# Expert weights in three rotating pairs of buffers, and loops of six experts, in a two-layer mixture-of-experts kernel

**Profile.** How to read it: one execution, slowest core, us unless ns; L and a number is a source line. 1 busy time by engine, 2 the same in 40 slices (tenths; PEclk the granted TensorE clock), 3 DMA queues, 4 the chain that set the end, 5 groups by cost and what they waited for, 6 DMA issues and landing times.

```text
span 2620.7 us, 45378 instructions
## 1 busy us (share of the span) xinstructions
PE 2419.4 (92%) x19002; PEld 1432.0 (55%) x19003; DVE 1023.3 (39%) x2380; ACT 502.6 (19%) x999; POOL 231.7 (9%) x392
## 2 busy tenths in 40 slices
PE   6999999999999989999999999999999898887775
PEld 2455545454444467777766455577677454444442
DVE  1226545366575342222222333435656521111112
ACT  2123222222231111110010212223222111111111
POOL 3000001000000011111111200000001011111111
PEclk8999999999999999999999999999999899999997
DMA  9111118233344389999999832133567699999993
GB/s 308 65 65 65 49 64 312 99 123 105 100 136 126 143 321 402 410 408 389 387 387 356 297 113 69 60 113 96 182 189 225 253 381 412 414 416 409 412 389 135
DMA packets 152027, 614.87 MB, mean 235 GB/s; under 512 B 16241, under 2 KB 20881, under 8 KB 135345
## 3 DMA queue, kind: packets, MB, share of 16 engines
q1 hardware_dynamic: 127234, 558.01, 56.2%
q0 software_dynamic: 24688, 55.41, 6.7%
HBM read 596.41 MB, written 42.11 MB: 244 GB/s over the span
## 4 chain that ended last, share of the span: by engine, by line
PE 67%; DMA 22%; DVE 6%; issue 2%; ACT 1%; POOL 0%; SPq 0%; DVEq 0%; POOLq 0%; ACTq 0%
DMA ring<-in_e_down_dram 21%; PE bank L1504 12%; PE bank L1358 11%; PE bank L1348 7%; PE bank L1773 6%; PE bank L1517 5%; PE score_banks L1790 4%; PE score_banks L1810 3%; PE bank L1675 2%; PE score_banks L1553 2%; PE turned_banks L1563 2%; PE bank L1577 2%; PE score_banks L1795 2%; PE bank L1766 2%; PE bank L1682 1%
## 5 line engine op out<-in xcount | busy, mean ns | idle before, releaser
L1504 PE MATMUL bank<-HT,ring 128*128 128x512 f32 (+1 forms) x1024 | 340.4, 487 | 0.8 <-ACT scr L1048 0.4
L1358 PE MATMUL bank<-ring,HT 128*128 128x512 f32 (+1 forms) x800 | 295.4, 526 | 0.0
L1773 PE MATMUL bank<-scr,ring 128*64 128x80 f32 x7936 | 282.8, 233 | 5.9 <-issue 4.8
L1773 PEld LDWEIGHTS bank<-scr,ring 128*64 128x64 f32 x7936 | 276.8, 137 | 19.8 <-issue 19.8
L1766 PE MATMUL bank<-ring,scr 128*64 128x256 f32 x1984 | 230.3, 386 | 39.5 <-DMA ring<-in_e_gate_dram 19.3
L1504 PEld LDWEIGHTS bank<-HT,ring 128*128 128x128 f32 x1024 | 190.7, 190 | 123.5 <-issue 111.2
L1358 PEld LDWEIGHTS bank<-ring,HT 128*128 128x128 f32 x800 | 149.4, 190 | 132.4 <-issue 126.4
L1766 PEld LDWEIGHTS bank<-ring,scr 128*64 128x64 f32 x1984 | 140.8, 138 | 131.7 <-DMA ring<-in_e_gate_dram 36.8
L1348 PE MATMUL bank<-HT,ring 128*128 128x512 f32 (+1 forms) x512 | 196.5, 542 | 1.8 <-ACT HT L1048 1.8
L1810 PE MATMUL score_banks<-ring,scr 128*64 128x512 f32 x512 | 134.6, 674 | 40.1 <-DMA ring<-in_e_down_dram 38.4
L1348 PEld LDWEIGHTS bank<-HT,ring 128*128 128x128 f32 x512 | 97.4, 192 | 92.6 <-issue 89.1
(11 more groups left out here) (292 smaller groups left out, 2690.2 us busy)
## 6 DMA issues: line engine op xcount, KB each, us to landing
ring<-in_e_down_dram SPq DMA_DIRECT2D x64, 2048.0 KB, 26.6
ring<-in_e_up_dram SPq DMA_DIRECT2D x62, 2048.0 KB, 27.9
ring<-in_e_gate_dram SPq DMA_DIRECT2D x62, 2048.0 KB, 27.5
ring<-in_w_in_dram SPq DMA_DIRECT2D x34, 2048.0 KB, 7.9
ring<-in_w_mod_dram SPq DMA_DIRECT2D x32, 1024.0 KB, 5.2
ring<-in_w_mod_dram SPq DMA_DIRECT2D x8, 2048.0 KB, 15.9
ys<-consts POOLq DMA_DIRECT2D x1, 10240.0 KB, 37.2
ring<-in_w_branch_dram SPq DMA_DIRECT2D x4, 2048.0 KB, 7.9
```

The costliest lines, as they stand in the source:

```text
L1358: m = pe.matmul(bank[:, 0:width], HT[:, k, t * P:t * P + P], w[:, k, 0:width], start=k == 0, stop=k == KT_D - 1)
L1504: m = pe.matmul(bank[:, 0:NQ], w[:, k, (ft % 4) * P:(ft % 4) * P + P], HT[:, k, 0:NQ], start=k == 0, stop=k == KT_D - 1)
L1773: m = pe.matmul(ps[bank][rows_, f * cap:f * cap + cap], w[:, k, f * P + hf * HALF:f * P + hf * HALF + HALF], XTv[:, k, :], start=k == 0, s ...
```

**Timings so far.**

| | before |
|---|---|
| time, median of 3 runs (lowest to highest) | 2620.55 us (2620.08 to 2621.15) |
| profiled execution: its own time, span | 2622.3 us, 2620.7 us |
| mean granted TensorE clock | 0.973 |
| PE, DVE, ACT, POOL busy | 92%, 39%, 19%, 9% of the span |
| chain that ended last | PE 67%, DMA 22% (e_down 21%), DVE 6%, issue 2% |
| DMA | 614.87 MB, mean 235 GB/s |
| queue "q8 instruction" | 72 packets, 1.18 MB |
| e_gate, e_up, e_down loads | 62, 62, 64 into the ring, 27.5, 27.9, 26.6 us from issue to landing |

**Computes.**

```python
def moe_ffn(t, w_router, router_bias, e_gate, e_up, e_down):
    scores = jax.nn.sigmoid((t @ w_router).astype(jnp.float32))
    ...                       # each token picks 2 of 32 experts; tokens are sorted by expert
    def expert_block(args):
        xb, e = args
        hmid = jax.nn.silu(xb @ e_gate[e]) * (xb @ e_up[e])
        return hmid @ e_down[e]
    ys = lax.map(expert_block, (xs, blk_e)).reshape(cap, D)
    ...                       # the two outputs of a token are weighted, added and put back
def reference(...):
    for l in range(DEPTH):
        ...                   # modulated norm, token mixer, residual
        f = moe_ffn(tokens, w_router, router_bias, e_gate[l], e_up[l], e_down[l])
        x = x + ga2 * f[:B * S].reshape(B, S, D)
        ...
    return rms_norm(x, final_g)
```

**Change tried.** The gate and up weights of expert e go to pair e % 3, where pairs 0 and 1 are the ring's slots 0, 1 and 3, 4, and pair 2 is the spare pair. Down weights still alternate between slots 2 and 5. The spare pair is first filled with expert 2, at the place where expert 29 was loaded. Gate and up of expert e + 3 are loaded once expert e has used its pair (e + 2 before); each is followed in the queue by the down weights of e + 2. TensorE's loop and the queue's loop take six experts in a turn: in TensorE six experts stand before the loop, four turns of six are in it, and two follow; the queue has four turns and five experts behind them. VectorE's, ScalarE's and GpSimd's code stays. The first weight blocks of layer 1's mixer go to other slots.

```diff
@@ constants
-APART = EXPERTS - 3
+APART = 2
...
-            user = [(-2, (s, v) if l else None) for s, v in ((g_full, done), (u_full, done), (y_full, 2 * done - 2),
-                                                         (g_full, done - 1), (u_full, done - 1))]
+            user = [(-2, (s, v) if l else None) for s, v in ((g_full, done - 1), (u_full, done - 1), (y_full, 2 * done - 2),
+                                                         (g_full, done), (u_full, done))]
...
-                add_block((l, "mod", n), kview(w_mod, at, at + 512), 512, "mod_p", n + 1, (3, 4, 2, 0)[n])
+                add_block((l, "mod", n), kview(w_mod, at, at + 512), 512, "mod_p", n + 1, ((0, 1, 2, 3) if l else (3, 4, 2, 0))[n])
...
-                used[slot] += EXPERTS // 2 - (1 if slot in (3, 4) else 0)
+                used[slot] += EXPERTS // 2 if slot % 3 == 2 else (EXPERTS + 1) // 3
...
-                def load_hidden(after, e, par):
-
-                    sp.wait_ge(g_full, eb + after + 1)
-                    load_expert(0, e, par)
-                    sp.wait_ge(u_full, eb + after + 1)
-                    load_expert(1, e, par)
+                def load_spare(c, e):
+
+                    src = ins[("e_gate", "e_up")[c]][l, e:e + 1] if isinstance(e, int) else ins[("e_gate", "e_up")[c]][l, bass.ds(e, 1)]
+                    sp.dma_start((APART_GATE, APART_UP)[c], src.rearrange("a (p k) n -> p (a k) n", p=P)
+                                 ).then_inc((apart_gate_loaded, apart_up_loaded)[c], 16)
+
+                def load_hidden(after, e, pair):
+
+                    for c in range(2):
+                        sp.wait_ge((g_full, u_full)[c], eb + after + 1)
+                        if pair < 2:
+                            load_expert(c, e, pair)
+                        else:
+                            load_spare(c, e)
 
                 def load_down(after, e, par):
 
                     sp.wait_ge(y_full, 2 * (eb + after + 1))
                     load_expert(2, e, par)
 
-                if not TILED[l]:
-                    with sp.Fori(1, EXPERTS // 2 - 2) as i:
-                        for j in range(2):
-                            load_hidden(2 * i + j - 2, 2 * i + j, j)
-                            load_down(2 * i + j - 2, 2 * i + j, j)
-                    load_hidden(APART - 3, APART - 1, 0)
-                    load_down(APART - 3, APART - 1, 0)
-                    load_hidden(APART - 2, APART + 1, 1)
-                    load_down(APART - 2, APART, 1)
-                    load_hidden(APART - 1, APART + 2, 0)
-                else:
-                    load_hidden(0, 2, 0)
-                    with sp.Fori(1, EXPERTS // 2 - 2) as i:
-                        for j in range(2):
-                            load_hidden(2 * i + j - 1, 2 * i + j + 1, 1 - j)
-                            load_down(2 * i + j - 2, 2 * i + j, j)
-                    load_hidden(APART - 2, APART + 1, 1)
-                    load_down(APART - 3, APART - 1, 0)
-                    load_hidden(APART - 1, APART + 2, 0)
-                    load_down(APART - 2, APART, 1)
-                load_down(APART - 1, APART + 1, 0)
-                load_down(APART, APART + 2, 1)
+                with sp.Fori(0, 4) as i:
+                    for m in range(6):
+                        load_hidden(6 * i + m, 6 * i + m + 3, m % 3)
+                        load_down(6 * i + m, 6 * i + m + 2, m % 2)
+                for e in range(24, EXPERTS - 3):
+                    load_hidden(e, e + 3, e % 3)
+                    load_down(e, e + 2, e % 2)
+                load_down(EXPERTS - 3, EXPERTS - 1, 1)
...
-                def hidden_weights(i, j, c):
-
-                    e = 2 * i + j if isinstance(i, int) else 0
-                    if e == APART:
-                        pe.wait_ge((apart_gate_loaded, apart_up_loaded)[c], 16 * (l + 1))
-                        return (APART_GATE, APART_UP)[c]
-                    if e == APART + 1:
-                        return expert_weights(pe, l, 3 + c, EXPERTS // 2 - 2, 512)
-                    if e == APART + 2:
-                        return expert_weights(pe, l, c, EXPERTS // 2 - 1, 512)
-                    return expert_weights(pe, l, 3 * j + c, i, 512)
+                def hidden_weights(i, m, c):
+
+                    pair, at = m % 3, 2 * i + m // 3
+                    if pair < 2:
+                        return expert_weights(pe, l, 3 * pair + c, at, 512)
+                    pe.wait_ge((apart_gate_loaded, apart_up_loaded)[c], 16 * ((EXPERTS // 3) * l + 1) + 16 * at)
+                    return (APART_GATE, APART_UP)[c]
+
+                def down_weights(i, m):
+
+                    return expert_weights(pe, l, 3 * (m % 2) + 2, 3 * i + m // 2, D)
 
                 def gathered_turn(j, arrived_, n):
 
                     wait_alone(pe, (xe_full[j], arrived_), (xt_ready, n))
                     turn_tokens(j, cap).then_inc(xt_full, 1)
 
-                def expert(i, j, next_too):
-
-                    n = eb + 2 * i + j + 1
+                def expert(i, m, next_too):
+
+                    n = eb + 6 * i + m + 1
                     pe.wait_ge(xt_full, n)
                     pe.sem_inc(xe_used, 1)
                     pe.wait_ge(xt_ready, n + 1)
-                    hidden(2, hidden_weights(i, j, 0)).then_inc(g_full, 1)
-                    hidden(3, hidden_weights(i, j, 1)).then_inc(u_full, 1)
+                    hidden(2, hidden_weights(i, m, 0)).then_inc(g_full, 1)
+                    hidden(3, hidden_weights(i, m, 1)).then_inc(u_full, 1)
                     if next_too:
-                        gathered_turn(1 - j, 8 * eb + 16 * (i + j) + 16, n + 1)
-                    w = expert_weights(pe, l, 3 * j + 2, i, D)
+                        gathered_turn((m + 1) % 2, 8 * eb + 48 * i + 16 * ((m + 1) // 2) + 16, n + 1)
+                    w = down_weights(i, m)
                     pe.wait_ge(hid_ready, n + 1)
                     pe.wait_ge(y_done, n)
-                    down_held(w, j)
-
-                def tiled(i, j, before, after):
-
-                    n = eb + 2 * i + j + 1
+                    down_held(w, m % 2)
+
+                def tiled(i, m, after):
+
+                    n = eb + 6 * i + m + 1
+                    before = not isinstance(i, int) or 6 * i + m > 0
                     pe.wait_ge(xt_full, n)
                     pe.sem_inc(xe_used, 1)
                     pe.wait_ge(xt_ready, n + 1)
                     pe.wait_ge(sg_ready, n - 1)
-                    hidden(2, hidden_weights(i, j, 0)).then_inc(g_full, 1)
+                    hidden(2, hidden_weights(i, m, 0)).then_inc(g_full, 1)
                     pe.wait_ge(hid_ready, n)
                     if before:
-                        turn_hidden(1 - j).then_inc(ht_full, 1)
-                    hidden(3, hidden_weights(i, j, 1)).then_inc(u_full, 1)
+                        turn_hidden((m + 1) % 2).then_inc(ht_full, 1)
+                    hidden(3, hidden_weights(i, m, 1)).then_inc(u_full, 1)
                     if after:
-                        gathered_turn(1 - j, 8 * eb + 16 * (i + j) + 16, n + 1)
+                        gathered_turn((m + 1) % 2, 8 * eb + 48 * i + 16 * ((m + 1) // 2) + 16, n + 1)
                     if before:
-                        tiled_down(i - 1 + j, 1 - j, n - 1)
-
-                def tiled_down(i, j, n):
-
-                    w = expert_weights(pe, l, 3 * j + 2, i, D)
+                        tiled_down(down_weights(i, m - 1) if m else down_weights(i - 1, 5), n - 1)
+
+                def tiled_down(w, n):
+
                     pe.wait_ge(ht_ready, n - eb)
                     pe.wait_ge(y_done, n)
                     down_tiled(w).then_inc(y_full, 2)
 
                 gathered_turn(0, 8 * eb + 16, eb + 1)
+                one = tiled if TILED[l] else expert
+                for m in range(6):
+                    one(0, m, True)
+                with pe.Fori(1, EXPERTS // 6) as i:
+                    for m in range(6):
+                        one(i, m, True)
+                for m in range(2):
+                    one(EXPERTS // 6, m, m == 0)
                 if TILED[l]:
-                    tiled(0, 0, False, True)
-                    with pe.Fori(0, EXPERTS // 2 - 2) as i:
-                        tiled(i, 1, True, True)
-                        tiled(i + 1, 0, True, True)
-                    tiled(EXPERTS // 2 - 2, 1, True, True)
-                    tiled(EXPERTS // 2 - 1, 0, True, True)
-                    tiled(EXPERTS // 2 - 1, 1, True, False)
                     pe.wait_ge(hid_ready, eb + EXPERTS + 1)
                     turn_hidden(1).then_inc(ht_full, 1)
-                    tiled_down(EXPERTS // 2 - 1, 1, eb + EXPERTS)
-                else:
-                    with pe.Fori(0, EXPERTS // 2 - 2) as i:
-                        for j in range(2):
-                            expert(i, j, True)
-                    for j in range(2):
```

(4 more changed lines are left out.)

**Forecast.** Layer 0's experts were taken as bound nearly equally by TensorE and the weight stream, layer 1's by weights. Layer 0 +20 us and layer 1 -10 us gave 2630 us, range 2606 to 2652.

**Effect.** Run time went up by 1.1%.

The change made the kernel slower: 2655.04 us (2646.97 to 2656.24, 4 runs) against 2620.85 us before (2620.08 to 2629.71, 4 runs). The recorded ratio of the two kernels is 1.0111, with a 95% interval of 1.0095 to 1.0127; the two medians alone give 1.0130, so the loss is known to some 5 us only, about 29 by the one and 34 by the other. The profiled execution took 2655.15 us, its span is 2653.6 us, 32.9 us more than before's 2620.7.

The account below looks back on a forecast made before the run.

Parts of the forecast that it names:

- the mechanism: Layer 0's TensorE loop body grows from two experts to six, 3,744 matmuls and weight loads; if not resident, all 32 experts pay fetch stalls.
- 20 us lost in layer 0: Layer 0's expert stage: 16 us lost, perhaps 25 where fetches land behind the weight stream; entered in the sum as +20.
- 10 us gained in layer 1: Layer 1's expert stage: the final dry stretch of the weight stream goes, 10 us less.
- slack there hides the fetches: Layer 1's loop body is under a third of layer 0's, and slack in that layer hides its fetches.
- 35 us between the jumps: Layer 0's expert stage: fetch gaps for all 32 experts, about 35 us against some 7 now.
- 3 x 4 = 12: Layer 0's TensorE loop: three jumps back of perhaps 4 us, entered as 12 us.
- the forecast's sum of 495 + 35 + 12 = 542 us: Layer 0's experts: TensorE alone needs 542 us from 946 on, ending at 1488 instead of 1472.
- a lead of two loads: Spare pair, filled early, is used as expert 2: TensorE runs up to two 2 MB loads ahead, 10 us at 410 GB/s.
- the dry stretch at the stage's end: End of layer 1's experts: stream at 162 GB/s while TensorE still works off four experts; its removal gives 10 us.
- The strongest way to the other side: Fetches stay hidden in the longer body, both layers gain 10 us, kernel takes 2601 us; faster by over 0.2% had 0.24.
- The waits for down weights in layer 0: Layer 0, 1000 to 1400 us: the lead removes most of 15.1 us of waits and the slow matmuls behind them.

**Why the prediction was right, and where it was not.**

The prediction said 2630 us, slower than before, in a range of 2606 to 2652; 2655.04 us was measured, 3 us above the range's end. The direction and the mechanism were right; the loss, 10 us forecast, was 29 us by the recorded ratio and 34 us by the medians. The forecast added 20 us lost in layer 0 to 10 us gained in layer 1; about 30 were lost in the one and none gained in the other.

**The main cause, stated outright.** Layer 0's loop of six experts, 3,744 matmuls and weight loads in a body, is fetched from memory in every turn, and TensorE stands still in part of the fetches. The kernel before with nothing changed but this body (and eight experts in place of four behind the loop) took 2662.0 us against 2622.9, a ratio of 1.0153, at least the whole loss of the change; the change with layer 0 put back, loop, buffers and loads, took 2625.9 us, 1.0009. In the change's trace TensorE stood for 44.8 us in layer 0's experts with nothing to wait for that the profile shows, against 6.3 before, and the instruction queue moved 88 packets there against 16; 16 packets for the six copies of an expert's code there make some 85 for 32 experts. The forecast named this mechanism, and it is right. It also said that layer 1, with a body under a third as long, would lose nothing by its code, since slack there hides the fetches. It lost nothing, but there was nothing to hide: its body of 1,080 was not fetched again, with no packet from 2295 to 2560 us.

**Its size: 16 to 25 us of loss forecast for layer 0, 30.0 measured.** The account of the stage, from the two traces: free-running TensorE needs 32 x 15.48 = 495.4 us in both. Before took 528.1, so 32.7 more: 15.1 of weight waits, 6.3 of code gaps (stops with no wait that the profile shows), and a rest of 11.3 for slower matmuls, start and end. The change took 558.1, so 62.7 more: no weight waits, 44.8 of code gaps, 17.9 of the rest. The difference is -15.1 + 38.5 + 6.6 = 30.0. The gaps were forecast at 35 us between the jumps and 3 x 4 = 12 at the loop's three jumps back, 47 in all; 28.6 and 16.2 us were measured, 44.8 in all, so the close sum is in part luck. The mis-sized term is the rest: the forecast's sum of 495 + 35 + 12 = 542 us put it at nothing and was then set against before's time, which has 11.3 us of it. The 6.6 us more go with the granted clock, which was 0.63, 0.50 and 0.50 behind the three jumps, so that 63 matmuls took 3.73, 4.52 and 4.52 us for 2.2, 6.1 us in sum.

**The step that failed: 10 us gained in layer 1.** The forecast took a lead of two loads, which the spare pair gives when it is filled early and used already for expert 2, as time, and said that the dry stretch at the stage's end goes. Layer 1's experts took 493.9 us after and 492.9 before. The stage is bound by the stream of weights, so a lead is no time in itself: the bytes are the same and eight loads are issued before the stage begins in both, so only the stretches count in which the stream runs dry. The end got fuller, by 2.5 MB or 6.0 us, though its last 30 us stayed dry; but the new order puts gate and up of expert e + 4 behind the wait for expert e's down product, and the start moved 3.1 MB less, 7.6 us. With layer 0 as before the kernel took 2625.9 us with this order and 2621.5 us with gate and up ahead of that wait, against 2622.9 us for the kernel before (ratio 0.9997, 0.9986 to 1.0008): the start was full again, and the end was as dry as before, with 154 GB/s in its driest 10 us, where the last three down loads wait for two down slots. That these two slots set the end is read from the trace and was not tried with a third one.

**The strongest way to the other side** was that the fetches stay hidden, with 2601 us. They do not, and layer 1 did not gain its 10 us either. Even a body of four experts in layer 0 was fetched in every turn, and that kernel took 2683.8 us, a ratio of 1.0233.

**The waits for down weights in layer 0** did vanish as forecast, but this does not show that the buffers did it: they vanish too with before's buffers and the long body, where TensorE is slower than the stream. What three pairs would gain in layer 0 without the fetches stays open: as this kernel is written, with down slots that alternate, the rotation needs a body of a multiple of six experts, and in layer 0 already four were too many.

**What to carry to other kernels.**

Before a loop is unrolled to make buffer rotation come out even, count the instructions of its body, and look in the trace for whether the present body is fetched: no packet on the instruction queue over many turns means that the body is not fetched again, and a body twice or three times as long may lose that at once. What counts is the instructions and not the turns: six experts of layer 1 (1,080) stayed, four of layer 0 (2,496) did not. In layer 0, with short matmuls of 35 ns, the fetched body brought 38.5 us more of gaps, where the waits that deeper buffers could remove came to 15.1 us. And in a stage that the weight stream bounds, ask of a deeper buffer only which dry stretch of the stream it fills, and check that the queue's order of waits opens no new one.

**What the runs showed of the hardware.**

- A TensorE loop body of 1,248 matmuls and weight loads ran from 1000 to 1400 us with not one packet on the instruction queue and no gap, and one of 1,080 from 2295 to 2560 us with no packet; bodies of 2,496 and 3,744 brought 94 and 89 packets in their stage. The Trainium skill (Runtime: NRT & Kernel Launch, Instruction fetch mechanics) gives TensorE an instruction memory of 128 KiB or 2,048 instructions, and the traces agree with a limit between 1,248 and 2,496.
- The same section of the Trainium skill says that crossing a 16 KiB boundary is mostly hidden. Here it was so only in part: a packet is 16.4 KB (2.42 MB in 148), and 88 packets in layer 0's experts came with 26 stops beside the three jumps, 28.6 us in all and 1.1 us on average, beside a weight stream that kept the DMA engines 96% busy (1000 to 1400 us).
- A jump back to a body that is fetched again stopped TensorE for 3.2 to 5.6 us (12 jumps in three kernels). In the two kernels with before's buffers (bodies of four and six experts) a second stop of 2.1 to 3.9 us followed after 27 matmuls; in the change one of 1.34 us at most after 63. The first matmuls after a jump could take twice their time, at a granted clock of 0.50.
- A shorter body that does not fit is worse than a longer one: four experts gave 67.4 us of issue on the hidden products, six gave 46.3, with six jumps back against three: 7 us a jump.
